# Routing and the first expert's rows taken from the un-normalised residual, in a two-layer hybrid trunk

## The diff under test

Routing: the turning of the residual of the second layer is put where the other norms have it, twelve of sixteen transposes ahead of the last three matmuls of the output projection; the copies of the turned banks are shared between ScalarE (three) and VectorE (one); the logits are ranked without the row's 1/rms, which the difference of the two top logits takes on GpSimd instead. First expert: the rows are gathered in plain float32 from `xr`, with 1/rms as the value in the one-hot matrix, and ScalarE and VectorE scale by the gain and split eight times 128x128 as they read the result. The normalised rows `h_td` are made after that (`scale_rows`), and GpSimd stores them after the token lists. Fills: two and three more. The exponential of the pair moves to the step with k = 1, with a table load after it.

```diff
@@ -345,6 +344,9 @@
         def turned(k):
             return ps[:, turned_bank(k), k % 4 // 2 * S:(k % 4 // 2 + 1) * S]
 
+        def first_rows(k):
+            return ps[:, ((2, 3), (6, 5))[k // 4][k % 2], k % 4 // 2 * P:(k % 4 // 2 + 1) * P]
+
         def passes_in_all(eng):
 
             eng.wait_ge(over_ready, 1)
...
@@ -574,10 +576,12 @@
             def list_tokens():
 
                 pool.wait_ge(ranked, 1)
+                pool.wait_ge(xg_low_done, 2)
                 for r in range(2):
                     link(pool.tensor_tensor(tmp8[:, r], selr[:, r], lg[:, :, :], ALU.mult))
                 add_up(top_l[:, :, :], tmp8)
-                pool.tensor_tensor(zt[:, :], top_l[:, 1], top_l[:, 0], ALU.subtract).then_inc(zdiff_done, 1)
+                link(pool.tensor_tensor(zt[:, :], top_l[:, 1], top_l[:, 0], ALU.subtract))
+                pool.tensor_tensor(zt[:, :], zt[:, :], rstd[:, 3, :], ALU.mult).then_inc(zdiff_done, 1)
                 pool.wait_ge(counts_copied, 1)
                 link(pool.tensor_scalar(place_a[:, :, :], counts[:, 0:NB, :], float(NE), None, ALU.mult))
                 link(pool.tensor_tensor(place_a[:, :, :], place_a[:, :, :], exp_e[:, :].unsqueeze(1).to_broadcast([P, NB, NE]), ALU.add))
...
@@ -647,10 +651,10 @@
             pool.wait_ge(tok_ready, 3)
             pool.dma_start(slot_dram[0:NE * P, :].rearrange("(p e) o -> p (e o)", p=P), slot_tok[:, :]).then_inc(list_cleared, 16)
             conv(1)
+            list_tokens()
             for b in range(NB):
                 pool.wait_ge(h_done, 2 * b + 1)
                 pool.dma_start(h_dram[b * P:(b + 1) * P, :], h_td[:, b, :]).then_inc(h_stored, 16)
-            list_tokens()
             place()
             pool.wait_ge(h_stored, 16 * NB)
 
...
@@ -733,18 +737,21 @@
                 act.activation(rms[:, q, 0:1], ss[:, q, 0:1], ACT.Sqrt, scale=1.0 / D, bias=eps_t[:, :]).then_inc(rms_done, 1)
                 if split:
                     turned_high(q, range(KC // 2))
+                if not split:
+                    for j in range(2):
+                        act.wait_ge(h_turned, KC // 2 * q + j + 1)
+                        act.activation(hT_plain[:, j:4:2, :], ps[:, j, :].rearrange("p (k t) -> p k t", k=2), ACT.Copy).then_inc(hT_plain_done, 1)
                 act.wait_ge(x_added, 3 * (q - 1) + 2)
                 act.activation(h_td[:, 1, 0:D // 2], xr[:, 1, 0:D // 2], ACT.Square, accum_out=ss[:, q, 1:2]).then_inc(sq_done, 1)
                 act.wait_ge(sq_done, done + 2)
-                if not split:
-                    for j in range(KC // 2):
-                        act.wait_ge(h_turned, KC // 2 * q + j + 1)
-                        act.activation(hT_plain[:, 2 * j:2 * j + 2, :], ps[:, j, :].rearrange("p (k t) -> p k t", k=2), ACT.Copy).then_inc(hT_plain_done, 1)
                 act.activation(ss_half[:, q, 0:1], ss[:, q, 1:2], ACT.Identity, scale=1.0 / D, bias=eps_t[:, :]).then_inc(sq_done, 1)
                 if split:
                     turned_high(q, range(KC // 2, KC))
                 act.wait_ge(x_added, 3 * (q - 1) + 3)
                 act.activation(h_td[:, 1, D // 2:D], xr[:, 1, D // 2:D], ACT.Square, accum_out=ss_half[:, q, 1:2]).then_inc(sq_done, 1)
+                if not split:
+                    act.wait_ge(h_turned, KC // 2 * q + 3)
+                    act.activation(hT_plain[:, 4:8:2, :], ps[:, 2, :].rearrange("p (k t) -> p k t", k=2), ACT.Copy).then_inc(hT_plain_done, 1)
                 act.wait_ge(sq_done, done + 4)
                 act.activation(rms[:, q, 1:2], ss_half[:, q, 1:2], ACT.Sqrt, scale=1.0 / D, bias=ss_half[:, q, 0:1]).then_inc(rms_done, 1)
                 for slot in slots:
...
@@ -882,6 +889,10 @@
                             gather_high(i, per_e, e + k // EG + 1)
                         high(t + 6, i, per_s)
                         high(t + 7, i, per_s)
+                    if i is None and k == 1:
+                        act.wait_ge(zdiff_done, 1)
+                        act.activation(zt[:, :], zt[:, :], ACT.Exp).then_inc(z_done, 1)
+                        load_table(ACT.Silu)
                     if i is None and k == LAST_STEP:
                         act.wait_ge(slot_turned, 1)
                         act.activation(slot_of[:, :, :], ps[:, 3, 0:NB * P].rearrange("p (b t) -> p b t", b=NB), ACT.Copy).then_inc(slot_copied, 1)
...
@@ -928,15 +939,15 @@
             norm(3, (), split=False)
             act.wait_ge(routed, 1)
             act.activation(lgT, ps[:, 4, 0:S], ACT.Copy).then_inc(lgT_ready, 1)
-            for b in range(NB):
-                act.wait_ge(h_done, 2 * b + 1)
-                act.activation(h_part[0][:, b, :], h_td[:, b, :], ACT.Copy).then_inc(h_high_done, 1)
             high(S_MOE + 2)
-            act.wait_ge(zdiff_done, 1)
-            act.activation(zt[:, :], zt[:, :], ACT.Exp).then_inc(z_done, 1)
-            for j in range(2):
-                act.wait_ge(first_gathered, j + 1)
-                act.activation(xg[0][:, 4 * j:4 * j + 4, 0, :], ps[:, (3, 6)[j], :].rearrange("p (k c) -> p k c", k=4), ACT.Copy).then_inc(xg_high_done, 1)
+            for k in range(KC):
+                act.wait_ge(first_gathered, 2 * (k // 4) + k % 2 + 1)
+                if k % 4 > 1:
+                    act.wait_ge(first_low_done, k - 1)
+                act.activation(xg[0][:, k, 0, :], first_rows(k), ACT.Copy, scale=gcols[:, GAIN[3] + k:GAIN[3] + k + 1]).then_inc(first_high_done, 1)
+            act.wait_ge(first_high_done, KC)
+            act.sem_inc(xg_high_done, 2)
+            load_table(ACT.Silu)
             high(S_MOE + 3)
             act.wait_ge(w_used, S_MOE + 2)
             act.activation(silu_t, ps[:, 0, :], ACT.Silu).then_inc(silu_done, 1)
...
@@ -1049,16 +1060,22 @@
 
             def norm_for_routing():
 
-                for n in range(3):
-                    add_rows(3, n)
-                dve.wait_ge(gain_loaded, 16)
-                for b, cols in HALVES[0:2]:
+                add_rows(3, 0)
+                add_rows(3, 1)
+                low(S_MOE + 1)
+                add_rows(3, 2)
+                dve.wait_ge(h_turned, KC // 2 * 3 + 4)
+                dve.tensor_copy(hT_plain[:, 5:8:2, :], ps[:, 3, :].rearrange("p (k t) -> p k t", k=2)).then_inc(hT_plain_done, 1)
+                for b in range(NB):
                     dve.wait_ge(rms_done, 6 + b + 1)
                     link(dve.reciprocal(rstd[:, 3, b:b + 1], rms[:, 3, b:b + 1]))
+
+            def scale_rows():
+
+                dve.wait_ge(gain_loaded, 16)
+                for b, cols in HALVES:
                     dve.scalar_tensor_tensor(out=h_td[:, b, cols], in0=xr[:, b, cols], scalar=rstd[:, 3, b:b + 1],
                                              in1=gnorm[:, 1, cols], op0=ALU.mult, op1=ALU.mult).then_inc(h_done, 1)
-                    if b == 0:
-                        low(S_MOE + 1)
 
             def bias_and_max(l, t):
                 n = P * (t + 1)
...
@@ -1167,16 +1184,10 @@
                     dve.tensor_tensor(cat[1][:, CC + c:CC + c + 2, :], cacc[:, c:c + 2, :], cat[0][:, CC + c:CC + c + 2, :], ALU.subtract).then_inc(cat_low_done, 1)
                 low(b + 10)
 
-            def h_low(b):
-
-                dve.wait_ge(h_high_done, b + 1)
-                dve.tensor_tensor(h_part[1][:, b, :], h_td[:, b, :], h_part[0][:, b, :], ALU.subtract).then_inc(h_low_done, 1)
-
             def route():
 
                 dve.wait_ge(summed, 1)
-                link(dve.tensor_tensor(lg[:, :, :], ps[:, 5, 0:NB * NE].rearrange("p (b e) -> p b e", b=NB),
-                                       rstd[:, 3, :].unsqueeze(2).to_broadcast([P, NB, NE]), ALU.mult))
+                link(dve.tensor_copy(lg[:, :, :], ps[:, 5, 0:NB * NE].rearrange("p (b e) -> p b e", b=NB)))
                 mine = lg[:, :, :].unsqueeze(3).to_broadcast([P, NB, NE, NE])
                 other = lg[:, :, :].unsqueeze(2).to_broadcast([P, NB, NE, NE])
                 link(dve.tensor_tensor(cmp_a[:, :, :, NE:2 * NE], other, mine, ALU.is_equal))
...
@@ -1188,18 +1199,24 @@
                 for r in range(2):
                     link(dve.tensor_scalar(selr[:, r], rank[:, :, :], float(r), None, ALU.is_equal))
                 dve.sem_inc(ranked, 1)
-                dve.scalar_tensor_tensor(out=h_td[:, 1, D // 2:], in0=xr[:, 1, D // 2:], scalar=rstd[:, 3, 1:2],
-                                         in1=gnorm[:, 1, D // 2:], op0=ALU.mult, op1=ALU.mult).then_inc(h_done, 1)
                 dve.wait_ge(counted, 1)
                 link(dve.scalar_tensor_tensor(out=possel[:, :, :], in0=ps[:, 4, 0:NB * NE].rearrange("p (b e) -> p b e", b=NB), scalar=1.0,
                                               in1=sel[:, :, :], op0=ALU.add, op1=ALU.mult))
                 for b in range(NB):
-                    dve.tensor_tensor(slot_of[:, b, :], iota_c[:, :], possel[:, b, 0:1].to_broadcast([P, P]), ALU.is_equal).then_inc(onehot_done, 1)
-                h_low(0)
-                h_low(1)
```

(80 more changed lines are left out.)

## What the kernel has to compute

```python
def rms_norm(x, g):
    xf = x.astype(jnp.float32)
    y = xf * lax.rsqrt(jnp.mean(xf * xf, axis=-1, keepdims=True) + NORM_EPS)
    return (y * g.astype(jnp.float32)).astype(x.dtype)

def moe_swiglu(h, w_router, w_gate, w_up, w_down):
    B, S, D = h.shape                       # 1, 256, 1024
    t = h.reshape(-1, D)
    logits = (t @ w_router).astype(jnp.float32)
    top_v, top_i = lax.top_k(logits, TOP_K) # 2 of 8
    top_w = jax.nn.softmax(top_v, axis=-1)
    combine = jnp.sum(jax.nn.one_hot(top_i, N_EXPERTS, dtype=jnp.float32) * top_w[..., None], axis=1)
    out = jnp.zeros_like(t)
    for e in range(N_EXPERTS):              # w_gate[e], w_up[e]: 1024 x 3584, w_down[e]: 3584 x 1024
        y = (jax.nn.silu(t @ w_gate[e]) * (t @ w_up[e])) @ w_down[e]
        out = out + combine[:, e:e + 1].astype(t.dtype) * y
    return out.reshape(B, S, D)

# in layer 1, after the attention and convolution heads:
    x = x + jnp.concatenate([attn_out, conv_out], axis=-1) @ w_out[layer]
    h = rms_norm(x, ffn_norm_g[layer])
    x = x + moe_swiglu(h, ...)
```

## The kernel as it stood

| what | value |
|---|---|
| measured, median of three | 1363.68 us |
| the profiled execution's own time | 1361.52 us |
| its span | 1359.4 us |
| PE busy | 1341.8 us, 99% of the span |
| DVE busy | 1096.8 us, 81% |
| ACT busy | 930.3 us, 68% |
| chain that ended last | PE 97%, DVE 1%, ACT 1% |
| mean bandwidth | 317 GB/s |
| granted TensorE clock, mean | 0.996 |

### One profiled run, no edit

One profiled execution on the slowest core, in us unless ns is written; L12 is line 12 of the kernel. 1 busy time (PEld: TensorE's weight loads), 2 busy tenths in 40 slices (PEclk: granted clock), 3 DMA queues, 4 the chain that ended last, 5 costly groups with the idle time before them and its releaser, 6 DMA issues.

```text
span 1359.4 us, 17436 instructions
## 1 busy us (share of the span) xinstructions
PE 1341.8 (99%) x7284; PEld 1133.0 (83%) x7285; DVE 1096.8 (81%) x748; ACT 930.3 (68%) x777; POOL 116.1 (9%) x138
## 2 busy tenths in 40 slices
PE   8999999999999999999999999999999999999997
PEld 8879999999678888888888888888888888888885
DVE  6766555567768888888888888888888988888996
ACT  6575333355767777777777777777777777777773
POOL 4310000002036400000000000000000000000010
PEclk9999999999989999999999999999999999999999
DMA  9746555545449999999999999999999999999993
GB/s 317 237 133 200 180 188 186 185 136 194 143 156 344 386 377 374 396 379 375 393 388 360 385 395 364 380 388 393 371 380 396 373 377 387 388 374 377 396 397 125
DMA packets 200548, 430.74 MB, mean 317 GB/s; under 512 B 9688, under 2 KB 46192, under 8 KB 200464
## 3 DMA queue, kind: packets, MB, share of 16 engines
q1 hardware_dynamic: 195088, 415.37, 84.3%
q0 software_dynamic: 4512, 13.45, 2.7%
q10 hardware_dynamic: 864, 0.74, 0.2%
HBM read 417.54 MB, written 7.35 MB: 313 GB/s over the span
## 4 chain that ended last, share of the span: by engine, by line
PE 97%; DVE 1%; ACT 1%; DMA 0%; issue 0%; ACTq 0%; DVEq 0%
PE ps L1349 94%; PE ps L1640 2%; PE ps L1622 0%; PE ps L1375 0%; PE ps L1507 0%; ACT hT_both L704 0%; DMA work_b<-in_ffn_norm_g 0%; ACT work_a L826 0%; DVE hT_both L990 0%; DVE xr L1245 0%; DVE w_low L977 0%; ACT work_a L742 0%; ACT w_high L696 0%; PE ps L1473 0%; DVE w_low L1030 0%
## 5 line engine op out<-in xcount | busy, mean ns | idle before, releaser
L977 DVE TENSOR_TENSOR w_low<-raw,w_high 128x2048 fp32r<-128x2048 f32 x387 | 892.0, 2306 | 171.0 <-ACT w_high L696 170.5
L696 ACT ACTIVATE w_high<-raw 128x2048 fp32r<-128x2048 f32 x390 | 747.1, 1916 | 290.2 <-PE ps L1349 290.2
L1349 PE MATMUL ps<-w_high,hT_both 128*128 128x512 f32 (+1 forms) x1920 | 600.1, 390 | 0.0
L1349 PEld LDWEIGHTS ps<-w_high,hT_both 128*128 128x128 f32 x1920 | 359.8, 189 | 71.5
L1349 PE MATMUL ps<-w_low,hT_both 128*128 128x512 f32 (+1 forms) x960 | 370.9, 386 | 0.0
L1349 PE MATMUL ps<-w_high,act_both 128*128 128x512 f32 x1072 | 343.4, 391 | 1.8 <-DVE act_both L1237 1.8
L1349 PEld LDWEIGHTS ps<-w_high,act_both 128*128 128x128 f32 x1072 | 202.1, 189 | 43.7 <-DVE act_both L1237 2.1
L1349 PEld LDWEIGHTS ps<-w_low,hT_both 128*128 128x128 f32 x960 | 181.2, 189 | 34.7
L1349 PE MATMUL ps<-w_low,act_both 128*128 128x512 f32 x536 | 209.4, 391 | 0.0
L1349 PE MATMUL ps<-hT_both,w_high 128*128 128x256 f32 x960 | 177.6, 284 | 2.0 <-DVE hT_both L990 1.0
L1349 PEld LDWEIGHTS ps<-hT_both,w_high 128*128 128x128 f32 x960 | 151.3, 192 | 4.0 <-issue 2.5
(11 more groups left out here) (269 smaller groups left out, 665.1 us busy)
## 6 DMA issues: line engine op xcount, KB each, us to landing
raw<-in_moe_w_gate SPq DMA_DIRECT2D x112, 1024.0 KB, 7.8
raw<-in_moe_w_up SPq DMA_DIRECT2D x112, 1024.0 KB, 7.7
raw<-in_moe_w_down SPq DMA_DIRECT2D x112, 1024.0 KB, 7.7
raw<-in_w_in SPq DMA_DIRECT2D x13, 1024.0 KB, 5.7
raw<-in_dense_w_gate SPq DMA_DIRECT2D x11, 1024.0 KB, 5.5
raw<-in_dense_w_up SPq DMA_DIRECT2D x11, 1024.0 KB, 5.4
raw<-in_dense_w_down SPq DMA_DIRECT2D x11, 1024.0 KB, 4.9
raw<-in_w_out SPq DMA_DIRECT2D x8, 1024.0 KB, 7.4
```

The source lines that it names most:

```text
L696: act.activation(w_part[0][:, s % PART_RING, :], raw[:, s % RAW_RING, :], ACT.Copy).then_inc(w_high_done, 1)
L977: dve.tensor_tensor(w_part[1][:, q, :], raw[:, r, :], w_part[0][:, q, :], ALU.subtract).then_inc(w_low_done, 1)
L1349: return pe.matmul(out_, lhsT, rhs, start=start, stop=stop, skip_group_check=True)
```

## Forecast, written ahead of the run

TensorE was taken to bound the kernel, with only the stretch from output projection to first full expert step able to move the end. 1.0 + 2.5 - 0.5 = 3.0 us saved gave 1360.8 us, range 1358.8 to 1364.2.

## Timing with the edit

Slower: a run takes 0.55% more time than it did.

The changed kernel takes 1369.78 us (median of four, 1367.37 to 1370.68), the kernel before 1362.78 us (1360.19 to 1363.76) beside it. The ratio is 1.0055, 95% interval 1.0043 to 1.0067: slower. The profiled execution took 1369.69 us, its span is 1368.0 us against 1359.4 us.

What follows compares the result with a forecast made beforehand.

Steps and rivals of the forecast that it cites:

- The forecast of the first expert's start: Routing to first expert matmul: float32 gather without the split starts it near 396.0 us instead of 396.98, 1.0 us saved.
- The forecast that the clock stays up: Start of the mixture: fewer, shorter TensorE gaps from 384 to 392 us keep full clock, 2.5 us saved, two chances in three.
- stores, lists and the later normalised rows are off the path: GpSimd's stores and token lists and the rows normalised after the gather: claimed off the path, with no time given.
- The moved exponential: ScalarE's stream in a step with little slack per slot: two table loads of 1.28 us, put at 0.5 us on TensorE.
- The strongest way to the other side: No gain: clock still falls, under the 32 float32 gather passes, which take up to 3.8 us longer: 1364.5 us; no separate chance.

## Looking back

### Why the prediction was wrong

**The main cause.** The change has one line, `pool.wait_ge(xg_low_done, 2)`, that makes GpSimd wait for the low part of the first expert's rows before it starts the token lists. By these lists it fetches the rows of expert 1. With that one line taken out of the changed kernel, the time went from 0.55% above the kernel before to 0.16% below it, 1359.43 us against 1361.85 us. Everything else in the change together is a gain of 2.4 us, where the sum of the forecast was 3.0 us; the line costs about 10 us.

**The forecast of the first expert's start (1.0 us ahead, near 396.0 us): right.** The first expert matmul started at 396.31 us in a trace that stood 0.6 us later from the outset, against 396.98 us before. The 16 plain float32 matmuls of the gather, counted as 32 passes, were put at 3.8 us and took 3.73 us.

**The forecast that the clock stays up (2.5 us): right.** The granted clock was 1.00 from 392 to 404 us, where it had been 0.88, 0.50 and 0.76. The first full step of 72 matmuls began 3.2 us earlier. It is not one profile alone: the mean granted clock was 0.994 to 0.997 in 31 executions of the kernel before, and 0.997 to 0.999 in the ten of the changed kernel without the added wait. The forecast gave fewer and shorter gaps of TensorE ahead of the gather as the reason; it was busy 7.2 us of the 8 us from 384 us instead of 6.2 us, but no run changed the gaps alone.

**The step that failed: "stores, lists and the later normalised rows are off the path".** The forecast put them at nothing without a number, and held that only the stretch up to the first full expert step could move the end. They were off the path by 9.4 us and no more. The fetch of expert 1's rows had gone out at 454.07 us, landed near 463.8 us, and TensorE asked at 473.17 us. The forecast never took this difference, and never asked when the lists would start. In the changed kernel the fetch went out 17.4 us later and TensorE stood still for 6.4 us, near 474 us, far behind the first full step. With the lists left late but the fetch put ahead of GpSimd's placing work (`place()`, the small operations that find where each token's result lies), the kernel took 1363.33 us, no slower than before within its interval; so the late fetch alone was worth about 0.49%, 6.7 us. Its ten executions lie in two groups, 1361.1 to 1361.4 us and 1362.8 to 1365.8 us, so that share is 4.4 to 8.0 us, by the group taken.

**A wait of 6 us became a delay of 17.** The list's operations started 6.3 us later and its first write 14.6 us later. Most of the small operations take 0.2 to 0.3 us each. Four of this chain took over 2 us, and each of the four ends within 0.1 us of the end of a VectorE subtraction of weights: one of 2.18 us, begun at 404.72 us, beside a subtraction of 2.29 us begun at 404.53 us, and the last, a cast of 2.12 us begun at 410.55 us, beside the second of two that fill 4.48 us from 408.14 us. From the first operation to the end of the last it took 14.3 us, against 6.5 us with the wait taken out and 5.7 us before. The Trainium skill, "SBUF — State Buffer", section "Who interferes with whom", says that a VectorE instruction with two SBUF inputs contends with a GpSimd instruction that reads SBUF. By that rule the trace agrees: 2.18 us where the same operation took 0.22 us in the kernel before. From the first list write to the read of the finished list it took 20.3 us, against 13.3 us before. Most of that growth is not the wait's doing, as it took 18.6 us with the wait taken out. Of the 17.4 us the one line accounts for 14.9 us; with it taken out the fetch still went out 2.5 us later than before, and with a slower landing and TensorE 2.0 us ahead the slack was 3.4 us.

**The clock after the wait.** Behind the 6.4 us of standing still, TensorE ran at half speed, 1.2 of 2.4 GHz, for 4 us (granted clock 0.51), which cost 2.1 us more: 8.43 us for work that had taken 6.34 us. The forecast had priced such a stretch at the start of the mixture and did not look for a second place that could pay it.

**The weights.** TensorE waited 2.9 us in three places for weights in the steps before expert 1's rows. In the changed kernel the transfers ran at 300, 188 and 107 GB/s in three windows from 416 us, where 386, 386 and 403 GB/s had been moved. With the wait taken out, low rates (122 and 241 GB/s) also came behind the list writes, from 412 us, and the waits for weights were 1.4 us. That the list writes cause the low rates is read from the windows, not shown. With the fetch put early and the lists late, 0.22% (3.0 us) remained above the kernel without the wait, and a slot landed 4 us late in its profile.

**The moved exponential (0.5 us on TensorE).** Not shown as a cost of the changed kernel: with a plain copy in place of the exponential and without its two table loads, besides the wait, the kernel took 1359.32 us instead of 1359.43 us. In the kernel before, moved alone, it came with 1.5 us more (interval 0.1 to 2.7 us). The trace of that run has 0.6 us of waiting behind the table loads, about what was forecast, and a longer stretch at half clock, whose cause is open.

**The strongest way to the other side** was named as a clock that falls under the float32 gather. It did not fall there. The way that came was a side chain on GpSimd that no term of the sum held. A small slip besides: 3.0 us off 1363.68 us is 1360.7 us, not the 1360.8 us of the forecast, and it changes nothing.

The account closes in the traces. At the start of the full step behind expert 1's rows the changed kernel stands 9.3 us behind the kernel before (489.25 against 479.95 us), the kernel without the wait 2.0 us ahead (477.99 us), the one with the early fetch 3.1 us behind (483.01 us); at the end of the span they are 8.6 us behind, 1.6 us ahead and 3.8 us behind. What decided the time in these profiles happened before 490 us.

### What to carry to other kernels

When work is called off the path, write its slack as a number: when it is done, and when the engine on the path asks for it. Here both stood in the trace (463.8 and 473.2 us), and any new wait on that side chain had to be held against 9.4 us, with its growth included: the GpSimd work that moved into a stretch of VectorE subtractions took 14.3 us instead of 6.5 us. Work that starts earlier on the path spends slack too: without the added wait 3.4 us of the 9.4 us were left. And read every added wait of a diff as a term of its own, also when the diff is about something else.

### What the runs showed of the hardware that was not expected

- Behind four indirect writes of 128 list entries each, among 1 MB weight transfers, come 12 us of transfers at 107 to 300 GB/s with a DMA share of 0.76 to 1.25; with the lists early, 122 and 241 GB/s at shares of 0.82 and 0.84 from 412 us; in the kernel before, 56 GB/s at a share of 1.07 in the window of 408 to 412 us. That the writes are the cause is not shown.
- Moving one short GpSimd chain by 7.9 us in the same kernel stretched its arithmetic from 6.5 to 14.3 us, for the same operations on the same sizes.
- A wait of 6.4 us on TensorE brought 4 us at half clock behind it, and the wait of 2.84 us in the kernel with the early fetch, with one of 0.26 us ahead of it, brought a granted clock of 0.94 in the 4 us from 440 us and 0.64 in the 4 us from 444 us.
